# Moving a depthwise convolution's operand and result between partitions within SBUF, and moving a reorder from a matmul's operand to the read of its PSUM result

**Profile.** One profiled execution on the slowest core, in us unless ns is written; L12 is line 12 of the kernel. 1 busy time (PEld: TensorE's weight loads), 2 busy tenths in 40 slices (PEclk: granted clock), 3 DMA queues, 4 the chain that ended last, 5 costly groups with the idle time before them and its releaser, 6 DMA issues.

```text
span 932.4 us, 16842 instructions; the slowest of 8 cores (914.2 to 932.4 us)
## 1 busy us (share of the span) xinstructions
PE 856.4 (92%) x5832; PEld 484.0 (52%) x5832; DVE 509.2 (55%) x823; ACT 401.6 (43%) x806; POOL 152.4 (16%) x222
## 2 busy tenths in 40 slices
PE   5799999979956999999999999999996999799996
PEld 2336667757734566665544444456663444344542
DVE  3758404636621942746578483267781575145468
ACT  2466443636624722452347543246662740211244
POOL 2300201212110010220067001011120000000035
PEclk9999999989987999999999999999998999999998
DMA  8936676888891279895453679777877049963003
GB/s 226 175 63 91 94 88 90 137 124 135 142 151 30 46 139 198 174 233 101 125 138 126 116 177 189 175 191 154 195 129 206 0 153 194 209 121 87 5 24 158
DMA packets 107958, 123.74 MB, mean 133 GB/s; under 512 B 82834, under 2 KB 86034, under 8 KB 101731
## 3 DMA queue, kind: packets, MB, share of 16 engines
q0 software_dynamic: 20944, 59.02, 41.2%
q1 hardware_dynamic: 86932, 63.65, 24.0%
HBM read 154.81 MB, written 28.57 MB: 197 GB/s over the span
## 4 chain that ended last, share of the span: by engine, by line
PE 71%; DMA 19%; DVE 4%; issue 2%; ACT 1%; SPq 1%; POOL 0%; DVEq 0%; ACTq 0%; POOLq 0%
PE ps L322 37%; PE ps L345 17%; DMA c_d<-co 7%; DMA gss<-Sout 6%; PE ps L333 4%; PE ps L423 3%; PE pst L372 2%; DMA slab<-wslab 2%; PE ps L396 2%; DMA reps<-e_d 2%; PE ps L721 1%; DVE Sout L1047 1%; PE ps L623 1%; DMA hA<-c_d 1%; SPq L1479 1%
## 5 line engine op out<-in xcount | busy, mean ns | idle before, releaser
L322 PE MATMUL ps<-hA,slab 128*128 128x384 bf16 (+1 forms) x1344 | 211.7, 317 | 2.7 <-ACT zr L918 2.0
L322 PE MATMUL ps<-hB,slab 128*128 128x512 bf16 x896 | 200.7, 381 | 5.0 <-DVE Sout L1047 5.0
L322 PEld LDWEIGHTS ps<-hA,slab 128*128 128x128 bf16 x1344 | 129.8, 98 | 77.4 <-issue 4.6
L322 PEld LDWEIGHTS ps<-hB,slab 128*128 128x128 bf16 x896 | 87.4, 98 | 107.1 <-issue 9.4
L1311 POOL DMA_DIRECT2D slab<-wslab x48 | 27.9, 583 | 381.0 <-PE ps L322 244.7
L1145 DVE TENSOR_TENSOR ur<-sg,ps 128x384 bf16<-128x384 bf16 (+2 forms) x40 | 23.2, 581 | 81.1 <-PE ps L322 81.1
L1315 POOL TENSOR_SCALAR small<-small 128x1 f32<-128x1 f32 (+3 forms) x51 | 29.8, 584 | 221.6 <-ACT on L877 167.1
L322 PE MATMUL ps<-za,slab 128*128 128x384 bf16 (+2 forms) x320 | 61.0, 351 | 4.7 <-DVE Sout L1047 4.7
L345 PE MATMUL ps<-slab,x1T 128*128 128x512 bf16 x256 | 58.5, 379 | 0.0
L423 PE MATMUL ps<-rep,wc 128*128 128x128 bf16 x640 | 48.6, 221 | 10.8 <-DMA reps<-e_d 9.7
L345 PE MATMUL ps<-slab,mT 128*128 128x512 bf16 x256 | 57.5, 379 | 0.2 <-DVE mT L1264 0.2
(11 more groups left out here) (188 smaller groups left out, 1341.9 us busy)
## 6 DMA issues: line engine op xcount, KB each, us to landing
slab<-wslab POOLq DMA_DIRECT2D x48, 1024.0 KB, 13.3
xt<-x_p SPq DMA_DIRECT2D x16, 512.0 KB, 10.9
S0f<-sgla SPq DMA_DIRECT2D x16, 512.0 KB, 8.3
gss<-Sout SPq DMA_DIRECT2D x16, 512.0 KB, 6.1
y_p<-xt SPq DMA_DIRECT2D x15, 512.0 KB, 2.7
xa<-x_p SPq DMA_DIRECT2D x8, 512.0 KB, 15.0
u_d<-ur SPq DMA_DIRECT2D x16, 256.0 KB, 4.7
c_d<-co SPq DMA_DIRECT2D x16, 256.0 KB, 8.3
```

The lines of the kernel that those rows point to most:

```text
L322: ins = pe.matmul(p[:, 0:n], lhsT=sl[:, k * 512 + off:k * 512 + off + 128], rhs=src[:, k, c0:c0 + n], start=(k == 0), stop=(k == 7))
```

**Timings so far.**

| | us |
|---|---|
| median of 3 runs | 938.33 (936.35 to 939.07) |
| the profiled execution, device time | 933.46 |
| its span (slowest core; others from 914.2) | 932.4 |
| TensorE busy | 856.4 (92%) |
| VectorE busy | 509.2 (55%) |
| ScalarE busy | 401.6 (43%) |
| GpSimd busy | 152.4 (16%) |
| DMA, mean | 133 GB/s, 107,958 packets, of which 82,834 under 512 B |

**Task.**

```python
def causal_dwconv(u, buf, w, b):
    ext = jnp.concatenate([buf.astype(u.dtype), u], axis=1)
    out = lax.conv_general_dilated(ext, w[:, None, :], window_strides=(1,), padding='VALID',
                                   dimension_numbers=('NWC', 'WIO', 'NWC'), feature_group_count=u.shape[-1])
    return out + b, ext[:, -(CONV_WIDTH - 1):]          # width 31, 1024 channels

def hybrid_layer(x, p, s0, conv_buf, ...):
    h = rmsnorm(x, g_pre)
    proj = h @ w_in
    q, k, v, z_a, r, glu_in, z_b, g_a, g_b = jnp.split(proj, SPLIT_POINTS, axis=-1)
    log_a = jax.nn.log_sigmoid(r @ w_a_up + b_a_up) / GLA_TAU            # the gate "z" of the kernel
    o, s_new = gla_chunked(q, k, v, log_a, s0)                           # gated linear attention, 4 heads
    o = rmsnorm(o, g_gla)
    y_a = (o * jax.nn.silu(z_a)) @ w_a_out
    glu_a, glu_g = jnp.split(glu_in, 2, axis=-1)
    u = glu_a * jax.nn.sigmoid(glu_g)
    cv, new_buf = causal_dwconv(u, conv_buf, w_dw, b_dw)
    cv = jax.nn.silu(layernorm(cv, g_ln, b_ln))
    y_b = (cv * jax.nn.silu(z_b)) @ w_b_out
    merged = jax.nn.sigmoid(g_a) * y_a + jax.nn.sigmoid(g_b) * y_b
    x = x + merged @ w_o
    x = x + jax.nn.sigmoid(x @ w_pg) * (p @ w_pe)
    return x, s_new, new_buf
```

**Patch.** u is moved by eight transfers per channel block, each from 16 partitions of `ur` to the 128 partitions of `rep`, both in SBUF; the convolution's result goes from `co` to `cv` in the same way. The tensors in memory are gone. The four time columns that the second half needs of the first (the halo) are kept in SBUF by copies on GpSimd. The decoding tokens travel in the same rows as the prompt (128 + 16 elements per phase), so in the first half `cv` has rows of 144 elements and the operations on it are split in two parts. The gate's matmul reads `rT` contiguously, and the Exp that reads its PSUM result takes it with the reordering stride. A few loads and one small group of matmuls of the decoding states change their place in order.

```diff
@@ pe_program, z
-                ins = pe.matmul(p[:, 0:m], lhsT=w, rhs=by_time(rT[:, c0:c0 + m]), start=True, stop=True)
+                ins = pe.matmul(p[:, 0:m], lhsT=w, rhs=rT[:, c0:c0 + m], start=True, stop=True)
@@ act_program, gate
-                A(out=L[:, c0:c0 + n], in_=ps.of("z", hf, hd, b)[:, 0:n], func=AF.Exp, scale=-1.0).then_inc(*a_Lx.up(hf, hd, b))
+                p, m = ps.of("z", hf, hd, b), min(n, 1024 - c0)
+                ins = A(out=L[:, c0:c0 + m].rearrange("p (j i o) -> p j i o", i=16, o=8), in_=by_time(p[:, 0:m]), func=AF.Exp, scale=-1.0)
+                if m < n:
+                    ins = A(out=L[:, 1024:1088], in_=p[:, m:n], func=AF.Exp, scale=-1.0)
+                ins.then_inc(*a_Lx.up(hf, hd, b))
@@ pe_program, conv
-            if hf == 0:
+            if hf:
+                pe.wait_ge(*o_hb.ge(c))
+            else:
                 pe.wait_ge(*e_sb[k].ge(c))
...
-                            ins = pe.matmul(ps_s[:, g * 16:(g + 1) * 16], lhsT=w, rhs=rep_s[k][:, g, 4 - b, :], start=(b == 0), stop=(b == 4))
+                            ins = pe.matmul(ps_s[:, g * 16:(g + 1) * 16], lhsT=w, rhs=past[k][:, g, 4 - b, :] if b else rep[k][:, g, 132:148], start=(b == 0), stop=(b == 4))
@@ dve_program, u
                     if b == 0 and (j >= 2 or hf):
-                        dve.wait_ge(*e_u[(j - 2) % 8].ge(*((hf, j - 2) if j >= 2 else (0, 6 + j))))
+                        dve.wait_ge(*e_rep[j % 2].ge(*((hf, j - 2) if j >= 2 else (0, 6 + j))))
...
@@ dve_program, squares (the LayerNorm's subtraction is split alike)
-                TT(out=sq[:, c, 0:nt], in0=cv[:, c, 0:nt], in1=cv[:, c, 0:nt], op=ALU.mult).then_inc(*v_sq.up(hf, c))
+                for to, of in zip(parts_t(hf, sq[:, c, :]), parts(hf, cv[:, c, :])):
+                    ins = TT(out=to, in0=of, in1=of, op=ALU.mult)
+                ins.then_inc(*v_sq.up(hf, c))
@@ pool_program
+            def halo_save(c):
+                pool.wait_ge(*e_rep[c % 2].ge(0, c))
+                pool.tensor_copy(out=halo[:, c], in_=rep[c % 2][:, :, 128:132]).then_inc(*o_hs.up(c))
+
+            def halo_back(c):
+                if c >= 2:
+                    pool.wait_ge(*g_conv.ge(1, c - 2, 1))
+                pool.tensor_copy(out=rep[c % 2][:, :, 0:4], in_=halo[:, c]).then_inc(*o_hb.up(c))
@@ sp_program
-        def store_u(hf, c):
+        def move_u(hf, c):
+            k, w = c % 2, 144 if hf == 0 else 128
             sp.wait_ge(*v_u.ge(hf, c, len(BL[hf]) - 1))
-            if hf == 0:
-                sp.dma_start(out=e_d[rows_of(c)], in_=ur[c % 2][:, HALF:HALF + 128].rearrange("p (o s) -> p o s", o=8)).then_inc(*e_u[c].up(0, c, "s"))
-            sp.dma_start(out=u_d[rows_of(c), :, hf * 128:hf * 128 + 128], in_=ur[c % 2][:, 0:HALF].rearrange("p (o n) -> p o n", o=8)).then_inc(*e_u[c].up(hf, c))
-
-        def load_rep(hf, c):
-            sp.wait_ge(*e_u[c].ge(hf, c))
-            k = c % 2
             if c >= 2:
                 sp.wait_ge(*g_conv.ge(hf, c - 2, 1))
-            if hf == 0:
-                sp.dma_start(out=rep[k][:, :, 4:132], in_=u_d[rows_of(c), :, 0:128].rearrange("(g c) o n -> (c o) g n", g=8)).then_inc(*e_rep[k].up(0, c, "p"))
-                sp.dma_start(out=rep_s[k][:, :, 4, :], in_=e_d[rows_of(c)].rearrange("(g c) o s -> (c o) g s", g=8)).then_inc(*e_rep[k].up(0, c))
-            else:
-                sp.dma_start(out=rep[k][:], in_=u_d[rows_of(c), :, 124:256].rearrange("(g c) o n -> (c o) g n", g=8)).then_inc(*e_rep[k].up(1, c))
-
-        def store_co(hf, c):
-            k = c % 2
+                if hf == 0:
+                    sp.wait_ge(*o_hs.ge(c - 2))
+            for g in range(8):
+                sp.dma_start(out=rep[k][:, g, 4:4 + w], in_=ur[k][16 * g:16 * g + 16, :, 0:w]).then_inc(*(e_rep[k].up(hf, c) if g == 7 else e_rep[k].up(hf, c, g)))
+
+        def move_co(hf, c):
+            k, w, cv, e = c % 2, 144 if hf == 0 else 128, CV[hf], e_cv[c % 4]
             sp.wait_ge(*a_co.ge(hf, c, 1))
             if hf == 0:
                 sp.wait_ge(*v_cos.ge(c))
-                sp.dma_start(out=cs_d[rows_of(c)].rearrange("(g c) o s -> (c o) g s", g=8), in_=co_s[k][:]).then_inc(*e_co[k].up(0, c, "s"))
-            sp.dma_start(out=c_d[hf, rows_of(c)].rearrange("(g c) o n -> (c o) g n", g=8), in_=co[k][:]).then_inc(*e_co[k].up(hf, c))
-
-        def load_cv(hf, c):
-            cv, e = CV[hf], e_cv[c % 4]
-            sp.wait_ge(*e_co[c % 2].ge(hf, c))
             if hf or c >= 4:
                 sp.wait_ge(*e.ge(*((hf, c - 4) if c >= 4 else (0, 4 + c))))
-            if hf == 0:
-                sp.dma_start(out=cv[:, c, HALF:HALF + 64], in_=cs_d[rows_of(c), 0:4, :].rearrange("c o s -> c (o s)")).then_inc(*e.up(0, c, "s"))
-            sp.dma_start(out=cv[:, c, 0:HALF], in_=c_d[hf, rows_of(c)].rearrange("c o n -> c (o n)")).then_inc(*e.up(hf, c))
+            for g in range(8):
+                sp.dma_start(out=cv[16 * g:16 * g + 16, c, :].rearrange("p (o n) -> p o n", o=8), in_=co[k][:, g, 0:w]).then_inc(*(e.up(hf, c) if g == 7 else e.up(hf, c, g)))
...
             for j in range(8):
-                if j:
-                    load_cv(hf, j - 1)
-                if j < 7:
-                    load_rep(hf, j + 1)
-                store_co(hf, j)
+                move_co(hf, j)
                 if j < 6:
-                    store_u(hf, j + 2)
+                    move_u(hf, j + 2)
```

More of the change, by code:

```diff
@@ L25 @@
 BL = [[(0, 384), (384, 384), (768, 320)], [(0, 512), (512, 512)]]
+STB = [[(0, 288), (288, 288), (576, 512)], [(0, 512), (512, 512)]]
 NCH = [9, 8]
@@ L32 @@
 RW = [272, 256]
-S_GB, S_ZB, S_WB, S_GA = {3: 10}, {1: 11, 5: 12}, {1: 13, 5: 14}, {1: 15}
+S_GB, S_ZB, S_WB, S_GA = {3: 10}, {1: 11, 5: 12}, {1: 13, 5: 14}, {3: 15}
 class Sig:
@@ L200, in build_program @@
     hrow = lambda hf, j: hb[hf][j % 2]
[L202 to L210, removed]
+    rep = [over(rT0, 2368 * i, f"rep{i}", [128, 8, 148], BF16, 4736) for i in range(2)]
+    wc = [over(rT0, 4736 + 5120 * h, f"wc{h}", [128, 20, 128], BF16, 14976) for h in range(2)]
+    co = [over(rT0, 14976 + 2304 * i, f"co{i}", [128, 8, 144], BF16, 19584) for i in range(2)]
+    ur = [over(rT0, 19584 + 2304 * i, f"ur{i}", [128, 8, 144], BF16, 24192) for i in range(2)]
+    SG = [[over(rT0, 24192 + 1024 * i, f"sg{f}{i}", [128, 512], BF16, 26240) for i in range(2)] for f in range(2)]
+    SG[0].append(over(rT0, 61056, "sg02", [128, 512], BF16, 64128))
+    attm = [over(rT0, 26240 + 1024 * i, f"attm{i}", [128, 512], BF16, 28288) for i in range(2)]
+    past = [over(rT0, 28288 + 1024 * i, f"past{i}", [128, 8, 4, 16], BF16, 30336) for i in range(2)]
     tap = [over(rT0, 30336 + 640 * i, f"tap{i}", [128, 20, 2, 8], BF16, 31872) for i in range(2)]
@@ L215, in build_program @@
     hB = over(rT0, 38528, "hB", [128, 8, 1088], BF16, 55936)
-    HT, CV = [hA, hB], [hB, hA]
-    qpad = over(rT0, 55936, "qpad", [128, 4, 512], BF16, 60032)
+    HT = [hA, hB]
+    CV = [over(rT0, 38528, "cv0", [128, 8, 1152], BF16, 56960), nc.alloc_sbuf_tensor_at("cv1", [128, 8, 1024], BF16, offset=rHA)]
+    halo = over(rT0, 65152, "halo", [128, 8, 8, 4], BF16, END)
+    qpad = over(rT0, 56960, "qpad", [128, 4, 512], BF16, 61056)
     S0b = [over(rT0, 2048 * i, f"S0b{i}", [128, 1024], BF16, 16384) for i in range(8)]
@@ L246, in build_program @@
     e_y = [dsig(f"d_y{i}") for i in range(3)]
-    e_u = [dsig(f"d_u{i}") for i in range(8)]
     e_rep = [dsig(f"d_rep{i}") for i in range(2)]
@@ L250, in build_program @@
     e_sb = [dsig(f"d_sb{i}") for i in range(2)]
-    e_co = [dsig(f"d_co{i}") for i in range(2)]
     e_cv = [dsig(f"d_cv{i}") for i in range(4)]
@@ L272, in build_program @@
     v_cum, o_runs = sig("v_cum"), sig("o_runs")
-    v_cos = sig("v_cos")
+    v_cos, o_hs, o_hb = sig("v_cos"), sig("o_hs"), sig("o_hb")
     o_nh = sig("o_nh")
@@ L282, in build_program @@
     in_chunks = lambda a: a.rearrange("p (j o i) -> p j o i", o=8, i=16)
-    by_chunk = lambda a: a.rearrange("p (o j i) -> p j o i", o=8, i=16)
+    by_chunk = lambda a: a.rearrange("p o (j i) -> p j o i", i=16)
+    phases = lambda hf, a: a.rearrange("p (o n) -> p o n", o=8)[:, :, 0:128]
+    parts = lambda hf, a: [a[:, 0:576], a[:, 576:1152].rearrange("p (o n) -> p o n", o=4)[:, :, 0:128]] if hf == 0 else [a]
+    parts_t = lambda hf, a: [a[:, 0:576], a[:, 576:1088].rearrange("p (o n) -> p o n", o=4)] if hf == 0 else [a[:, 0:1024]]
+    tokens_s = lambda a: a[:, 0:576].rearrange("p (o n) -> p o n", o=4)[:, :, 128:144]
     by_time = lambda a: a.rearrange("p (j o i) -> p j i o", o=8, i=16)
@@ L332, in yb_group @@
             for k in range(8):
-                ins = pe.matmul(p[:, 0:m], lhsT=w(k), rhs=by_chunk(cv[:, k, 0:1024])[:, c0 // 128:(c0 + m) // 128], start=(k == 0), stop=(k == 7))
+                ins = pe.matmul(p[:, 0:m], lhsT=w(k), rhs=by_chunk(phases(hf, cv[:, k, :]))[:, c0 // 128:(c0 + m) // 128], start=(k == 0), stop=(k == 7))
             if m < n:
                 for k in range(8):
```

(49 more changed lines are left out.)

15 lines of the change are left out of this document (5 added, 10 removed).

**Outcome.** The kernel now needs 2.5% less time.

| | before | after |
|---|---|---|
| median, us | 938.7 (936.35 to 942.47, 4 runs) | 914.18 (907.72 to 914.68, 4 runs) |
| ratio | | 0.975, 95% interval 0.9703 to 0.9798 |
| profiled execution: slowest core, us | 932.4 | 913.1 |
| TensorE busy, slowest core, us | 856.4 | 847.5 |
| DMA packets on that core | 107,958 | 66,487 |

The kernel is 24 us faster. In some executions of any of these kernels the cores of one die show a lower granted clock and the time is some per cent longer; every time and ratio here is from executions outside that state. The first fence is from the page of the kernel after: its chain of waits by engine, and the rows of the convolution's matmuls, of the state update and of the copy of the result.

What follows compares the result with a forecast made beforehand. TensorE was taken to bound the kernel, busy 856 of 932 us. From 938 us, less 11 for z and 16 for the transfers, plus 7 given back, it predicted 918 us, range 904 to 932.

Steps and rivals of the forecast that it cites:

- 9 us net: Moving u and the convolution's result within SBUF: 16 us saved on transfers, against 7 us given back.
- z, forecast as 11 us: Gate's matmul on TensorE: contiguous operand saves 1.4 us per head, 11 us over four heads in two halves.
- The transfers, forecast as 16 us: TensorE's waits before the LayerNorm statistics and the convolution's matmuls: direct moves save together 16 us.
- 7 and 3 were forecast: Wait before the statistics: first half about 4 us (second leg) plus 3 (first leg); second half 3 of 7.4.
- The 3 us that fewer small packets were to give: First half, last result's first leg on a busy queue: half of the small packets gone, 3 us more.
- the wait for the convolution's operand would fall by 6 us: TensorE's wait before the convolution's matmuls: some 6 of 9.7 us saved.
- The row that it used: [rows 1]: 9.7 us of waiting before the convolution's matmuls, taken as for the operand sent through memory and back.
- eight issues as 3 to 4 us per move: Eight issues instead of two add 3 to 4 us latency per move, hidden except for each half's first and last.
- The give-back, forecast as 7 us: Loss of 7 us: unhidden issues, split VectorE operations, GpSimd's halo copies, waits uncovered at the weight slabs.
- The way to the slower side, forecast as 955 us: Issues stall on a full queue, u late some 2 us at each of 16 steps: near 955 us; slower 0.07.

**Why the prediction was right in its time, and where its reasons failed.**

The forecast was 918 us, a range of 904 to 932 and a chance of 0.87 for faster. The measured 914.2 us, a ratio of 0.975, lies in it. About half of that is insight and half is luck. The gate's matmul, forecast at 11 us, gave 12. The other half was forecast as 9 us net from moving u and the result within SBUF, and those moves gave nothing that can be measured; two parts of the change that the prediction gave no price filled the gap.

**The main cause.** The largest part is the gate's matmul, z. Taking its operand contiguously was worth 12 us by itself (ratio 0.9871, 0.9823 to 0.9919). The order of the decoding state's work in the last stage was worth about 6 us by itself (0.9937, 0.9903 to 0.9971). The rest is about 5 us by these ratios and 10 us on the mean of the cores, and it is the convolution's data path, but not the transfers from partition to partition: with both u and the result sent through memory as before, and everything else of the change kept, the kernel took 911.7 us, a ratio of 0.9776 (0.9723 to 0.9828) against 0.975 (0.9703 to 0.9798) for the whole change. What is left after z and the order lay in that kernel in the first half's loop, which took 88.7 us instead of 98.6. It is the merging of the decoding tokens into the prompt's rows by elimination: loading the past rows contiguously, the other suspect, gave 0.9982 (0.995 to 1.0014) alone. The trace points the same way, as TensorE's waits in that loop were for the tokens' own load, 7.4 us on the mean of the cores, and are gone with the merged rows. The merging itself was not run alone, so this last step is argued and not shown.

**z, forecast as 11 us: right.** The forecast priced each head at the 1.83 us that 1,024 strided columns took in the chain of waits, less 0.41 us at the rate of contiguous matmuls beside them. The matmul of 512 columns fell from about 1,087 to 379 ns. That ScalarE's Exp now reads PSUM with a stride was named as a possible cost; for 512 columns there was none, 594 ns against 596. The Trainium skill says in SBUF — State Buffer, section Door 1: The DMA port swizzle, that each access which crosses to a new 16-byte line of SBUF pays, so that bf16 may be strided for free by no more than eight elements. The operand here stepped by 16 bf16, and the trace agrees with it by the two times just given.

**The transfers, forecast as 16 us: right in their first half, wrong in the second.** That the last result reaches the statistics sooner was right: the stretches from the loops' ends to the statistics shrank by 4.1 and 7.7 us on the mean of the cores, where 7 and 3 were forecast, and TensorE's wait for the squares in front of the statistics went from 18 to 24 us on a core to 9 to 12. The 3 us that fewer small packets were to give in the first half did not come: the last result lands 17 to 19 us behind its last issue, where its store had taken 20 to 24, and its eight issues take 5 to 7 us more. That the wait for the convolution's operand would fall by 6 us was wrong: it rose from 5 to 10 us on a core to 3 to 18. The forecast had read these waits as the price of u's way through memory. The row that it used named the decoding tokens' load, and the second half, where u goes the same way and no tokens travel, had waited 0.1 us. That half's loop became 8.8 us longer.

**Why: the issues.** The prediction sized eight issues as 3 to 4 us per move and called them hidden, since the data are needed two steps of 11 us after they are ready. Both were off. One issue took 543 ns at the least and 585 to 600 in the median, so a move takes 5 us or more. And in the second half TensorE is ready for a block of u 11.5 to 17.1 us after VectorE has made it, not 22. For the last block of the slowest core 5.2 us went behind the eight issues of a result, 5.7 on u's own issues and 7.7 until the last piece landed, 18.6 in all; TensorE was ready for it 13.6 us after it was made, and waited 5.5. Two moves per step are 16 issues, 11 to 13 us on that core in a step of about 11, and SyncE's queue was issuing for 79 to 84 us of 90 in the second half's loop, where before it had 15 to 23. The cause is shown: with the same transfers, but four of the result's eight issued by ScalarE, the kernel took 882.5 us, a ratio of 0.947 (0.9417 to 0.9523) instead of 0.975, the second half's loop took 78.7 us instead of 87.4, and the waits for the operand were gone. How full the queue is does not decide by itself. With only u sent through memory the queue was issuing for 50 to 56 us of 90 and the loop still took 85.5; with only the result sent through memory it was issuing for 52 to 59 and the loop took 79.4. The harm comes from the eight issues of a result that stand ahead of u.

The Trainium skill says in DMA: Bandwidth & Descriptors, section Issuing engines are not separate DMA queues, that issuing from several engines "will only save the time on the sequencer it takes to initiate the DMA, which is usually small relative to the DMA itself". For one transfer the trace agrees, 0.6 us of issue against 2.7 to 7.1 us from issue to landing in the median; sixteen in a step are not small, and here spreading them was worth about as much again as the whole change under study, 0.028 of the time before against 0.025.

**What the moves win and lose.** Against the kernel with both transfers through memory, the changed one wins 3.7 and 6.0 us between the loops' ends and the statistics, loses 4.9 and 5.8 in the loops, and is 2.9 us shorter over the span, all on the mean of the cores.

**The first half's loop, not foreseen.** It got 5.0 us shorter although SyncE had more to issue. In the kernel before single issues took up to 10 us, on six of the eight cores the longest of them for one of the decoding tokens' own 32 KB stores, the queue spent 62 to 72 us of 110 on issuing, and single loads of the tokens took up to 13.5 us to land. With one transfer for prompt and tokens together, even through memory, the queue spent 11 to 19 us and the loop took 88.7 us. The moves then put 4.9 us back on it.

**The give-back, forecast as 7 us.** It was 10.7 us in the two loops, and it was put down to the wrong stages; nothing was lost at the slabs (2.1 us of waiting before, 2.2 after).

**The way to the slower side, forecast as 955 us.** Its mechanism, late u behind a busy queue, is what the second half's loop shows, but in one or two waits of 2 to 6 us on a core, 8.8 us with the slower clock behind them, and not 2 us at all sixteen steps.

**The order of the last stage, not priced.** The description of the change named it as a few loads and a small group of matmuls that change their place. The chain of waits of the kernel before had the second longest of its waits, after the 23.5 us of the last result, on a store of the decoding state right there:

```profile
789.68 22.96 DMA gss<-Sout
```

**What to carry to other kernels.**

Count a queue's issues per step, set their sum against the step, and look at what stands ahead of the transfer that is needed first: an issue of half a microsecond is cheap alone, and eight of them ahead of an urgent transfer are 5 us. A second engine's queue may be the cheapest cure. Measure the time from data ready to data needed in the trace instead of counting steps. When a way through memory looks slow, read which transfer is waited for and look at the issuing queue's timeline; long issues and late landings there may come from small transfers beside the large ones, and merging those into the others' rows may win what a new path was meant to win. Price the "small reorderings" in a diff by a run of their own.

**What the hardware showed that was not expected.**

- A matmul whose moving operand steps by 32 bytes took about 1,087 ns for 512 columns, 379 when contiguous; the same reorder done by ScalarE where it reads PSUM cost nothing (594 ns against 596).
- An issue of a transfer from SyncE took at least 543 ns when it moved 32 to 36 KB from 16 partitions of SBUF to 128, and 360 ns for a store of 256 KB; between these two the larger transfer was the cheaper to issue.
- The granted clock fell where TensorE waited: in the 22 us around the wait for the squares the changed kernel's slowest core had 0.77 (the lower of the two levels, 1.2 GHz, from 271.8 to 282.0 us, behind a wait that began at 268.5), core 0 of the one with half of the issues on ScalarE 0.92 in the same window, and the mean clock of that kernel was 0.988 to 0.994 on all cores against 0.972 to 0.987. The windows' columns are us, busy us of PE, PEld, DVE, ACT and POOL, the granted clock, DMA share and GB/s; the changed kernel first:

```profile
262.00:284.00 22.00, 11.73 (x91) 8.05 (x89) 3.86 (x9) 4.45 (x10) 0.00 (x0) 0.77 0.71 122
```

and the other one:

```profile
262.00:284.00 22.00, 20.04 (x125) 11.87 (x124) 12.88 (x19) 17.91 (x33) 0.00 (x0) 0.92 0.07 14
```
